# Loads by tiles at the start, a norm's factor moved behind the products, first tiles of layer norms written directly, and a last norm in pairs

## The chip, the cores and the metric

The kernel runs on one core of one Trainium2 chip. The metric is the device time of one execution in microseconds (us). About 0.2% of it is what a measurement of this kernel can tell from no change.

## The reference

Two residual blocks run one behind the other on one sequence of 256 tokens with 2048 features, in float32. The first ends each sub-layer in a layer norm, the second begins each layer with an rms norm, and a final rms norm ends it:

```python
def layer_norm(x, g, b):
    mu = jnp.mean(xf, axis=-1, keepdims=True)
    var = jnp.mean(jnp.square(xf - mu), axis=-1, keepdims=True)
    return (xf - mu) * lax.rsqrt(var + LN_EPS) * g + b
def rmsnorm(x, g):
    return xf * lax.rsqrt(jnp.mean(xf * xf, axis=-1, keepdims=True) + EPS) * g
# first block, two layers (short convolution mixer, then differential attention):
x = layer_norm(DEEPNORM_ALPHA * x + mix, ln_g[layer, 0], ln_b[layer, 0])
x = layer_norm(DEEPNORM_ALPHA * x + conv_ffn(x, ...), ln_g[layer, 1], ln_b[layer, 1])
# second block, layer 0: z = h @ w_in; dilated attention + gated linear attention
h = h + ab_layer(rmsnorm(h, norm_g[0]), ab_w_in[0], ...)
# second block, layer 1: z = h @ w_in; s5 scan + gated linear attention ("hgrn")
h = h + cd_layer(rmsnorm(h, norm_g[1]), cd_w_in[0], ...)
return rmsnorm(h, final_g)
```

All products with a weight matrix are of 2048, 1024 or 5632 rows of weights by up to 11264 columns.

## The kernel before, in words

Activations are held transposed: XA holds 16 tiles of 128 features by 256 tokens in float32. A factor that belongs to a feature is a column of numbers, one for each partition; a factor that belongs to a token (the root of a norm) is a row of 256 numbers, the same in all partitions.

Each float32 product is made of three bf16 products: a number is split into a high half (its bf16 rounding) and a low half (the bf16 rounding of what is left), and the kernel adds high by high, high by low and low by high. XH and XL are the halves of the activations, WS holds those of the weights. A chunk of weights is 512 rows by 512 columns (1 MB). It is loaded by SyncE into a ring WF of RF = 3 places (`load`, L437 to L443), ScalarE writes its high half (`hi`, L1070 to L1078), VectorE its low half (`lo`, L1566 to L1573), into a ring WS of RB = 5 places. ScalarE and VectorE do this LA = 3 chunks ahead of the chunk whose place in the program they are at. TensorE's `gemm` (L603) runs over the chunks of a group of 512 output columns: 4 tiles of input by 4 tiles of output by 3 products is 48 matmuls of 256 columns for each chunk, and counts the chunk on the semaphore s_mm. Two PSUM buffers PSG take turns between groups. All loops are unrolled.

Every engine has its own program in a fixed order, written by hand: a main line of gemms, and a list of side flows (`Side`). At fixed places (in `gemm`: after the second tile of a chunk, and twice or three times behind it) an engine takes one step of the flow that stands first. A flow's next step comes only when the engine's program reaches it, and an engine that waits in a step holds up all that stands behind it. The same flows exist on each engine, with equal counts of steps so that they meet.

At the start SyncE loads four groups of four tiles of the input (L447) and the first three chunks in turns, then constants and parameters (L450 to L452), then further chunks; GpSimd at once loads the first half chunk of a later matrix (`keep_load`, L495), for the halves of the last layer's weights that it writes to DRAM while the first block runs.

A layer norm (`layer_norm`, L1155 on ScalarE, L1680 on VectorE) works on pieces EAGER of 1, 1, 2, 4, 4 and 4 tiles: VectorE subtracts the mean (L1688) and multiplies by the reciprocal root (L1708), ScalarE applies gain and bias in place (L1166) and writes XH (L1170), VectorE writes XL (L1678). TensorE keeps running on dummy products (`fill`, 40 of them) until the first XL. The last layer norm (L = 3) works on four pieces of four tiles, and ScalarE writes squares (L1174) in place of XH; TensorE sums them (16 matmuls with the matrix ONE_D), then `rms_norm` (L1176, L1714) takes root and reciprocal (L1179, L1718), VectorE multiplies each tile by gain and factor into scratch (L1728), ScalarE and VectorE split it. Only then comes the first gemm of the second block ("kb"), then "qb" and "glow" (16 columns wide), and "vb".

The residual at the end of the second block's layer 0 ("ab_out") adds four groups of four tiles (L1672). The square of the last four (L1143), their sum on TensorE, root, reciprocal, products and halves stand between its last matmul and the first of "u". Behind "u" starts the side flow `s5` (L2158 to L2181 on VectorE, 16 rounds), while TensorE works on "fd", "qd" and "idd". The final norm does the same once more, with two scratch buffers for four stores.

Of the kernel before, what the change touches and what calls it, by code (L numbers as in the profile page):

```python
# [24 lines left out]
RF = 3  # L25
RB = 5
LA = 3
KEPT = 46
# [109 lines left out]
def weight_groups(A):  # L138
# [28 lines left out]
    add("kb", w, 3584)  # L167
    add("qb", w, 3072)
    add("glow", w, 5120, width=16, rows=[0])
# [8 lines left out]
    for name, col in (("u", 0), ("fd", 2048), ("qd", 1024), ("idd", 3072)):  # L178
        for j in range(2):
            add(name, w, col + 512 * j)  # L180
# [16 lines left out]
def two_block_model(nc, A, out):  # L197
    ctx = ExitStack()
    with ctx:
# [21 lines left out]
        ROOT = sb("ROOT", [128, 4])  # L221
# [6 lines left out]
        d_x = [sem(f"d_x{g}") for g in range(4)]  # L228
        d_w = [sem(f"d_w{i}") for i in range(RF)]
# [19 lines left out]
        s_msq, s_var, s_sqrt, s_nrm = (sem(n) for n in ("s_msq", "s_var", "s_sqrt", "s_nrm"))  # L249
# [19 lines left out]
        s_store = sem("s_store")  # L269
# [13 lines left out]
        def halves_there(i):  # L283

            if kept(i):
                return d_ws[i % RB], 16 * ((i - first_kept) // RB + 1)
            return s_lo, raw(i) + 1
# [52 lines left out]
        PIECES = len(EAGER)  # L340

        def x_ready(phase):

            if phase == 0:
                return [(s_xl, k // 4 + 1) for k in range(NT)]
            out_ = []
            for p, (_, n) in enumerate(EAGER):
                out_ += [(s_xl, 4 + PIECES * (phase - 1) + p + 1)] * n
# [68 lines left out]
        XO = [scr(R + 2048, 4, T), scr(R + 3072, 4, T)]  # L417
# [13 lines left out]
        def sync_program():  # L431
            def load(i):
# [8 lines left out]
                if r >= RF:  # L441
                    nc.sync.wait_ge(s_lo, r - RF + 1)
                nc.sync.dma_start(shaped(WF, r % RF, rows, g["width"]), src).then_inc(d_w[r % RF], 16)  # L443

            for g in range(4):
                src = A["xT"].rearrange("(t p) n -> p t n", p=128)[:, 4 * g:4 * g + 4, :]
                nc.sync.dma_start(tiles(g), src).then_inc(d_x[g], 16)  # L447
                if g < RF:
                    load(g)
# [3 lines left out]
            for i in range(RF, first_kept):  # L453
# [5 lines left out]
            for g in range(4):  # L459
                nc.sync.wait_ge(s_store, g + 1)  # L460
                nc.sync.dma_start(out_v[:, 4 * g:4 * g + 4, :], XO[g % 2]).then_inc(d_out[g % 2], 16)
            nc.sync.wait_ge(d_out[0], 32)
            nc.sync.wait_ge(d_out[1], 32)
# [3 lines left out]
        def gpsimd_program():  # L467
# [48 lines left out]

            keep_load(0)
# [70 lines left out]

        def tensor_program():
# [11 lines left out]
            def gemm(gi, xh, xl, ready=None, row_major=False, rate=1, before=None, tail=None):  # L603
# [6 lines left out]
                for c, k0 in enumerate(g["rows"]):  # L610
# [5 lines left out]
                    nc.tensor.wait_ge(*halves_there(i))  # L616
# [14 lines left out]
                    for kk in range(nk):  # L631
                        k = k0 // 128 + kk
                        if ready and ready[k] != seen:
                            seen = ready[k]
                            nc.tensor.wait_ge(*seen)
# [1708 lines left out]
```

## Time and profile before

| | |
|---|---|
| time, median of three (lowest, highest) | 3160.26 us (3158.15, 3163.94) |
| the profiled execution's own time | 3157.82 us |
| its span in the trace | 3156.5 us |
| TensorE matmul busy | 3056.5 us, 97%, 26094 instructions |
| VectorE busy | 2139.0 us, 68% |
| ScalarE busy | 1447.5 us, 46% |
| GpSimd busy | 671.9 us, 21% |
| mean granted TensorE clock | 0.993 |
| moved from and to HBM | 218 GB/s over the span |

Busy shares are averages over stages. A stretch of the trace tells more: a row gives its length, the busy time of PE, PEld (weight loads), DVE, ACT and POOL in it with their numbers of instructions, the mean granted TensorE clock (1.00 is the upper of its two levels, 2.4 GHz), the share of the DMA engines and what they moved. In rows of the timeline "[0.96 <-DVE XL L1678]" says that the engine was idle for 0.96 us before this instruction, and that what it waited for was VectorE's write of XL on line 1678. PE is TensorE, DVE is VectorE, ACT is ScalarE, POOL is GpSimd, SP is SyncE; SCR is a scratch tensor that many things share.

### The profile page before, as it was taken

To read this page: it belongs to the slowest core of one execution; us is meant where nothing else is said; L and a number is where in the kernel's file an instruction comes from. 1 tells how busy PE (TensorE), PEld (TensorE's weight loads), DVE (VectorE), ACT (ScalarE), POOL (GpSimd) and SP (SyncE) were. 2 spreads that over 40 slices of the span, in tenths; PEclk is the share of its full clock that TensorE was granted. 3 is DMA by queue.
4 is the path that set the end of the run, shared out by engine and by line. 5 is a ranking of instruction groups with operands and counts; after the bars stand their busy time and mean duration, and the time that the engine had idled before them with its cause. 6 is when DMAs were issued, how large, how long until landed. Compare 5 with 4: busy or idle time off the path is not lost. (4 is left out here: it accounts for less than half of the span.)

```text
span 3156.5 us, 58130 instructions
## 1 busy us (share of the span) xinstructions
PE 3056.5 (97%) x26094; PEld 2606.0 (83%) x26094; DVE 2139.0 (68%) x1978; ACT 1447.5 (46%) x1362; POOL 671.9 (21%) x752
## 2 busy tenths in 40 slices
PE   8999899999999999999999999999999999999987
PEld 7888788888888888568888888887686888776876
DVE  6777777777757566556767877665676555796654
ACT  4433554454434444564545555444554444113542
POOL 3655145454555200000210000000220000013300
PEclk9999999999999999999999999999999999999999
DMA  9888489888898554453766666753545455554342
GB/s 340 298 302 305 163 280 313 297 305 293 311 321 284 197 195 168 162 179 127 256 238 228 216 212 220 247 188 134 183 152 186 162 174 180 204 209 169 134 149 106
DMA packets 305785, 693.30 MB, mean 220 GB/s; under 512 B 16240, under 2 KB 20464, under 8 KB 299520
## 3 DMA queue, kind: packets, MB, share of 16 engines
q1 hardware_dynamic: 269952, 564.22, 51.9%
q0 software_dynamic: 35584, 125.36, 11.0%
q8 instruction: 205, 3.36, 0.4%
q14 instruction: 44, 0.36, 0.0%
HBM read 625.56 MB, written 63.96 MB: 218 GB/s over the span
## 5 line engine op out<-in xcount | busy, mean ns | idle before, releaser
L596 PE MATMUL PSG<-XH,WS 128*128 128x256 bf16 x11296 | 1876.9, 273 | 29.0 <-DVE WS L1573 14.1
L1573 DVE TENSOR_TENSOR WS<-WF,WS 128x2048 bf16<-128x2048 f32 (+1 forms) x487 | 1200.7, 2490 | 615.7 <-ACT WS L1078 615.4
L596 PE MATMUL PSG<-XL,WS 128*128 128x256 bf16 x5648 | 1543.7, 273 | 0.0
L596 PEld LDWEIGHTS PSG<-XH,WS 128*128 128x128 bf16 x11296 | 1108.3, 98 | 174.7 <-issue 37.3
L1078 ACT ACTIVATE WS<-WF 128x2048 bf16<-128x2048 f32 (+1 forms) x487 | 913.6, 1899 | 627.2 <-PE PSG L596 235.0
L596 PE MATMUL PSG<-SCR,WS 128*128 128x256 bf16 x6720 | 744.6, 273 | 3.6 <-DVE SCR L2094 3.6
L596 PEld LDWEIGHTS PSG<-SCR,WS 128*128 128x128 bf16 x6720 | 658.9, 98 | 85.6 <-issue 3.9
L596 PEld LDWEIGHTS PSG<-XL,WS 128*128 128x128 bf16 x5648 | 554.0, 98 | 67.1
L513 POOL TENSOR_TENSOR SCR<-SCR 128x1024 bf16<-128x1024 f32 x92 | 236.5, 2571 | 10.5 <-DMA weight_halves<-SCR 9.1
L596 PE MATMUL PSG<-WS,XH 128*128 128x512 bf16 x640 | 190.4, 379 | 0.0
L596 PE MATMUL PB<-SCR 128*128 128x128 f32 (+3 forms) x928 | 151.4, 327 | 21.5 <-issue 7.8
L596 PEld LDWEIGHTS PB<-SCR 128*128 128x128 f32 (+2 forms) x928 | 126.4, 191 | 42.1 <-issue 23.5
L1797 DVE SCALAR_TENSOR_TENSOR SCR<-PSG,PR,SCR 128x254 f32<-128x254 f32 (+1 forms) x352 | 142.4, 471 | 19.0 <-ACT SCR L1251 18.4
L499 POOL DMA_DIRECT2D SCR<-cd_w_in x80 | 58.0, 725 | 420.1 <-PE PSG L596 404.8
L596 PEld LDWEIGHTS PSG<-WS,XH 128*128 128x128 bf16 x640 | 62.1, 98 | 72.4 <-issue 2.7
L596 PE MATMUL PSG<-WS,XL 128*128 128x512 bf16 x320 | 121.3, 379 | 0.0
L1251 ACT ACTIVATE SCR<-PSG,PR 128x256 f32<-128x256 f32 x176 | 84.9, 562 | 70.0 <-PE PSG L596 69.9
L1099 ACT ACTIVATE SCR<-PSG 128x1024 f32<-128x1024 f32 x34 | 34.7, 1020 | 168.8 <-PE PSG L596 168.8
L508 POOL CAST SCR<-SCR 128x1024 bf16<-128x1024 f32 x92 | 106.7, 1160 | 3.5 <-PE PSG L596 3.4
L526 POOL DMA_DIRECT2D SCR<-s_cT_re x1 | 0.5, 544 | 435.3 <-DVE XL L1678 435.3
L542 POOL DMA_DIRECT2D s_rotation<-SCR x16 | 8.5, 532 | 382.3 <-ACT SCR L1353 382.3
L481 POOL TENSOR_TENSOR SCR<-SCR 128x128 f32<-128x128 f32 x84 | 42.5, 505 | 170.5 <-PE PB L596 117.5
(243 smaller groups left out, 1733.7 us busy)
## 6 DMA issues: line engine op xcount, KB each, us to landing
WF<-ffn_w_up SPq DMA_DIRECT2D x176, 1024.0 KB, 6.6
WF<-ffn_w_down SPq DMA_DIRECT2D x88, 1024.0 KB, 6.5
WF<-ab_w_in SPq DMA_DIRECT2D x56, 1024.0 KB, 5.2
WF<-a_w_in SPq DMA_DIRECT2D x48, 1024.0 KB, 8.3
weight_halves<-SCR POOLq DMA_DIRECT2D x184, 256.0 KB, 5.8
WS<-weight_halves SPq DMA_DIRECT2D x46, 1024.0 KB, 4.8
SCR<-cd_w_in POOLq DMA_DIRECT2D x80, 512.0 KB, 7.0
WF<-a_w_out SPq DMA_DIRECT2D x16, 1024.0 KB, 7.5
```

What stands on the lines that cost most here:

```text
L481: nc.gpsimd.tensor_tensor(to[:, :, 0:half], mid, src[:, :, 0:half], ALU.subtract)
L499: nc.gpsimd.dma_start(KW[n % 2], src).then_inc(d_keep[n % 2], 16)
L508: t = own.mark(nc.gpsimd.tensor_copy(KH, w))
L513: t = own.mark(nc.gpsimd.tensor_tensor(KL, w, KH, ALU.subtract))
L526: nc.gpsimd.dma_start(CT[i].rearrange("p a b -> p (a b)"), A[name]).then_inc(d_s5c, 16)
L542: nc.gpsimd.dma_start(CSD[n], TCS).then_inc(d_csst, 16)
L596: return nc.tensor.matmul(o, lhsT, rhs, start=start, stop=stop, skip_group_check=True)
L1078: act(shaped(WH, i % RB, rows, g["width"]), shaped(WF, r % RF, rows, g["width"]), ACT.Copy).then_inc(s_hi, 1)
L1099: act(dst, rowwise(ps) if row_major else ps[:, :, :], func, scale=scale).then_inc(s_evac[gi % 2], 1)
L1251: t = act(dst[:, n, :], ps[:, n, :], ACT.Identity, bias=pr("f_bias", 88 * l + f), scale=pr("f_conv", 264 * l + 176 + f))
L1573: tt(l, w, h, ALU.subtract).then_inc(s_lo, 1)
L1797: ins = stt(dst[:, n, sh:T], ps[:, n, 0:T - sh], pr("f_conv", 264 * l + 88 * tap + f), dst[:, n, sh:T], ALU.mult, ALU.add)
```

## The change

Five edits, in the programs of all engines.

1. Start. The first four tiles of the input and of the first chunk come as eight loads of one tile each, in turns; the next three chunks come as four loads each behind one load of four input tiles. ScalarE and VectorE split them tile by tile, TensorE waits tile by tile. Two further chunks come ahead of the constants. GpSimd's first load waits until TensorE has done two chunks.
2. `gemm` on TensorE. Where the input tiles become ready one by one (s_xl), it waits for XH alone, does the 8 matmuls that read XH, then waits for XL and does the 4 that read it.
3. Layer norms 0 to 2: for tiles 0 and 1 ScalarE writes XH from the normalised tile with gain and bias at once; VectorE computes the same in float32 into SUMS, subtracts XH and has XL. XA of the two tiles is written behind that.
4. Rms norms of the second block. The gain of a feature goes into XH and XL (`weighted_high`, `weighted_low`), without the factor of the token. The first groups' results are multiplied by it on VectorE (`factored`: kb, glow, qb; u). While the last of these groups runs, XH and XL are rewritten with gain and factor (`scaled`, `scaled_high`) for the groups behind. Layer norm 3 works on pieces EAGER and leaves weighted halves; squares and sums of the first rms norm become side flows in kb. For "u" and "fd" the rows of weights come in the order 1024, 1536, 0, 512, so that the first chunk needs tiles 8 to 11, which ab_out finishes early.
5. Final norm. ScalarE multiplies by the gain into XW while cd_out1 still runs; the last group is added and squared in two pairs of tiles; then factor times XW: groups 0, 2 and 3 on VectorE, group 1 on GpSimd; four stores from four places.

The diff's core (left out: counts of semaphores, and the final part of ScalarE, which mirrors what stands here):

```diff
@@ sync_program
+            for k in range(4):
+                nc.sync.dma_start(XA[:, k, :], xt[:, k, :]).then_inc(d_tile[k], 16)
+                load_tile(0, k)
+            for i in range(1, FIRST):
+                nc.sync.dma_start(tiles(i), xt[:, 4 * i:4 * i + 4, :]).then_inc(d_x[i], 16)
+                for k in range(4):
+                    load_tile(i, k)
+            load(FIRST)
+            load(FIRST + 1)
@@ gpsimd_program
+            nc.gpsimd.wait_ge(s_mm, 2)
             keep_load(0)
...
+            nc.gpsimd.wait_ge(s_rr, 1)
+            nc.gpsimd.wait_ge(s_xw, 2)
+            nc.gpsimd.tensor_tensor(four(XW, 1), four(XW, 1), bc(STAT[:, 3, :], 4), ALU.mult).then_inc(s_store_g, 1)
@@ tensor_program
+                        if ready and ready[k] and ready[k][0] is s_xl:
+                            if ready[k] != seen:
+                                nc.tensor.wait_ge(s_xh, ready[k][1])
+                            for o, first, ab in sums:
+                                mm(o, *ab[0], first, False)
+                                mm(o, *ab[2], False, False)
+                            if ready[k] != seen:
+                                seen = ready[k]
+                                nc.tensor.wait_ge(*seen)
+                            for o, first, ab in sums:
+                                last = mm(o, *ab[1], False, sp)
...
-            for g in range(4):
-                nc.tensor.wait_ge(s_sq, 20 + g + 1)
-                sum_tiles(1, SQF[g % 2], g == 0, g == 3).then_inc(s_tile, 1)
-            fill(32)
+            def rms_sums():
+                yield from idle(7)
+                sum_features(24, 1, True, False)
+                sum_features(25, 1, False, False)
+                yield
+                yield
+                sum_features(26, 1, False, False)
+                sum_features(27, 1, False, True)
+                yield
@@ vector_program
+            def weighted_low(k, p, a, n):
+                nc.vector.wait_ge(s_xh, X_RMS[k] + p + 1)
+                for i in range(a, a + n):
+                    t = stt(XL[:, i, :], XA[:, i, :], pr("norm", 16 * k + i), XH[:, i, :], ALU.mult, ALU.subtract)
+                t.then_inc(s_xl, 1)
...
+                    if L < 3 and p < 2:
+                        nc.vector.wait_ge(s_nrm, PIECES * L + p + 1)
+                        ts(SUMS[:, p, :], XA[:, a, :], pr("ln_g", 16 * L + a), pr("ln_b", 16 * L + a),
+                           ALU.mult, ALU.add).then_inc(s_pre, 1)
+                        nc.vector.wait_ge(s_pre, 2 * L + p + 1)
+                        low_half(p, phase, a, 1, SUMS[:, p:p + 1, :])
+                    elif p and (L == 3 or p > 2):
+                        low(p - 1)
...
+            def scaled(k, p, a, gi, XN):
+                for i in range(4):
+                    t = stt(XN[p % 2][:, i, :], XA[:, a + i, :], pr("norm", 16 * k + a + i), STAT[:, 3, :],
+                            ALU.mult, ALU.mult)
+                t.then_inc(s_nrm, 1)
+                nc.vector.wait_ge(s_xh, X_SCALED[k] + p + 1)
+                nc.vector.wait_ge(s_mm, groups[gi]["first"] + p + 1)
+                tt(four(XL, a // 4), XN[p % 2], four(XH, a // 4), ALU.subtract).then_inc(s_xl, 1)
+            def factored(gi, dst, scale=1.0):
+                nc.vector.wait_ge(s_mm, done(gi))
+                stt(dst, PSG[gi % 2][:, :, :], scale, bc(STAT[:, 3, :], 4), ALU.mult, ALU.mult).then_inc(
+                    s_evac[gi % 2], 1)
+            def rms_first(gi):
+                for g in range(4):
+                    nc.vector.wait_ge(s_sq, 20 + g + 1)
+                    add_tiles(24 + g, SQF[g % 2])
+                    if g < 2:
+                        yield
+                yield from idle(8)
+                rms_factor(0)
+                yield from idle(5)
+                for p in range(4):
+                    yield from idle(3)
+                    scaled(0, p, 4 * p, gi, XN0)
...
+            for g in (0, 2, 3):
+                nc.vector.wait_ge(s_xw, g + 1)
+                tt(four(XW, g), four(XW, g), bc(rr, 4), ALU.mult).then_inc(s_store, 1)
```

Where `rms_sums` ends up on TensorE: the row before the first matmul of kb, and those before and after its fourth chunk. Before, the sums (16 of ONE_D) and the dummy products (32) stood ahead of kb:

```order
L596 MATMUL PB<-ONE_D 128x256 x40
L596 MATMUL PB<-SCR,ONE_D 128x256 x16
L596 MATMUL PB<-ONE_D 128x256 x32
L596 MATMUL PSG<-XH,WS 128x256
L596 MATMUL PSG<-XL,WS 128x256
```

Now the last tile of kb's third chunk, then two of the sums, two tiles of the fourth chunk, the other two sums (each reads a SUMS that VectorE's TENSOR_REDUCE writes):

```order
L645 MATMUL PSG<-XH,WS 128x256 x8
L645 MATMUL PSG<-XL,WS 128x256 x4
L645 MATMUL PB<-SUMS,ONE_D 128x256 x2
L645 MATMUL PSG<-XH,WS 128x256 x8
L645 MATMUL PSG<-XL,WS 128x256 x4
L645 MATMUL PSG<-XH,WS 128x256 x8
L645 MATMUL PSG<-XL,WS 128x256 x4
L645 MATMUL PB<-SUMS,ONE_D 128x256 x2
```

The 16 sums of squares of whole tiles have become 4 sums of one tile each, inside kb, behind what VectorE adds up.

On VectorE, at the same place, before (WS is the low half of a weight chunk; L1708 the last product of layer norm 3):

```order
L1708 TENSOR_TENSOR XA<-XA,STAT 128x1024
L1718 RECIPROCAL STAT<-STAT 128x256
L1728 SCALAR_TENSOR_TENSOR SCR<-XA,PR,STAT 128x256 x2
L1678 TENSOR_TENSOR XL<-SCR,XH 128x256
```

and now:

```order
L1894 TENSOR_TENSOR XA<-XA,STAT 128x1024
L1854 SCALAR_TENSOR_TENSOR XL<-XA,PR,XH 128x256 x8
L1746 TENSOR_TENSOR WS<-WF,WS 128x2048
L1766 TENSOR_REDUCE SUMS<-SCR 128x256 x4
L1746 TENSOR_TENSOR WS<-WF,WS 128x256
L1746 TENSOR_TENSOR WS<-WF,WS 128x2048 x2
L1908 RECIPROCAL STAT<-STAT 128x256
L1923 SCALAR_TENSOR_TENSOR SCR<-PSG,STAT 128x1024
```

The halves of layer norm 3, one weight chunk, and then four reductions in a row stand ahead of the reciprocal, and the result of kb leaves PSUM on VectorE.

On VectorE at the end of "u", before (L2158 is the first instruction of the side flow s5):

```order
L1573 TENSOR_TENSOR WS<-WF,WS 128x2048 x5
L2158 TENSOR_TENSOR SCR<-PB,SCR 128x1024
L2159 TENSOR_TENSOR SCR<-PB,SCR 128x1024
L2161 TENSOR_TENSOR SCR<-SCR 128x512
```

and now:

```order
L1919 TENSOR_TENSOR XL<-SCR,XH 128x1024
L1923 SCALAR_TENSOR_TENSOR SCR<-PSG,STAT 128x1024
L1914 SCALAR_TENSOR_TENSOR SCR<-XA,PR,STAT 128x256 x4
L1919 TENSOR_TENSOR XL<-SCR,XH 128x1024
L2386 TENSOR_TENSOR SCR<-PB,SCR 128x1024
```

The result of the second group of u and the last four scaled tiles have moved in ahead of s5's first instruction, which is now L2386.

## Rows read from the trace of the kernel before

**Rows 1.** Page, first part: busy us, share of the span, instructions.
```profile
PE 3056.5 (97%) x26094; PEld 2606.0 (83%) x26094; DVE 2139.0 (68%) x1978; ACT 1447.5 (46%) x1362; POOL 671.9 (21%) x752
```
**Rows 2.** Waits of TensorE over the span: for whom, us, times, longest.
```profile
PE PSG L596 <- DVE XL L1678: 11.7, 13, 1.2
```
**Rows 3.** Stretches: from:to, length, busy us (instructions) by engine, clock, DMA, GB/s.
```profile
0.00:13.20 13.20, 0.00 (x0) 0.00 (x0) 3.59 (x3) 5.20 (x4) 1.60 (x9) 1.00 0.88 311
359.80:373.00 13.20, 10.01 (x90) 8.31 (x88) 12.00 (x17) 8.76 (x17) 0.00 (x0) 1.00 0.01 2
2182.80:2212.20 29.40, 22.82 (x153) 18.41 (x151) 20.97 (x28) 16.75 (x27) 0.51 (x1) 0.94 0.01 2
2228.00:2254.00 26.00, 26.00 (x239) 22.77 (x238) 10.03 (x6) 9.77 (x7) 0.00 (x0) 1.00 0.60 204
2643.90:2658.80 14.90, 11.28 (x91) 9.15 (x89) 10.70 (x19) 6.37 (x8) 0.00 (x0) 1.00 0.00 0
2699.00:2872.00 173.00, 162.54 (x1138) 120.61 (x1135) 165.04 (x178) 31.07 (x58) 17.58 (x33) 0.98 0.58 206
3137.10:3156.50 19.40, 3.71 (x9) 2.50 (x8) 9.49 (x18) 2.81 (x3) 0.00 (x0) 0.65 0.31 108
```
**Rows 4.** Timeline of the start: start us, us, engine, line, what, count [idle <-releaser].
```profile
4.37 1.06 ACT L1222 ACTIVATE XH<-XA 128x1024 bf16<-128x1024 f32 x1 [2.35 <-DMA XA<-xT]
...
13.23 0.37 PE L596 MATMUL PSG<-XH,WS 128*128 128x256 bf16 x1 [13.23 <-DVE WS L1573]
...
31.00 0.28 PE L596 MATMUL PSG<-XH,WS 128*128 128x256 bf16 x1 [0.35 <-DVE WS L1573]
```
**Rows 5.** Page, DMA issues: count, KB each, median us to landing.
```profile
SCR<-s_bT_re POOLq DMA_DIRECT2D x8, 64.0 KB, 2.9
...
out<-SCR SPq DMA_DIRECT2D x4, 512.0 KB, 3.0
```
**Rows 6.** Timeline of layer norm 0.
```profile
357.07 0.69 DVE L1655 TENSOR_TENSOR XA<-XA,PSG 128x512 f32<-128x512 f32 x1 [2.73 <-PE PSG L596]
...
358.78 1.03 PE L596 MATMUL PB<-SCR,ONE_D 128*128 128x256 f32 x4
...
365.13 0.27 PE L596 MATMUL PSG<-XH,WS 128*128 128x256 bf16 x1 [0.96 <-DVE XL L1678]
...
372.93 0.27 PE L596 MATMUL PSG<-XH,WS 128*128 128x256 bf16 x1 [1.15 <-DVE XL L1678]
```
**Rows 7.** Single lines over the span: count, ns minimum/median/maximum.
```profile
L1166 ACT ACTIVATE XA<-XA,PR x64: 582/586/603, 363.5 to 2198.2; 128x256 f32<-128x256 f32 x64
...
L1593 DVE TENSOR_REDUCE SUMS<-SCR x18: 1880/1933/1973, 328.1 to 3128.6; 128x256 f32<-128x1024 f32 x18
...
L1728 DVE SCALAR_TENSOR_TENSOR SCR<-XA,PR,STAT x48: 476/479/486, 2204.3 to 3153.0; 128x256 f32<-128x256 f32 x48
```
**Rows 8.** Timeline from layer norm 3 to the end of kb.
```profile
2180.12 0.69 DVE L1655 TENSOR_TENSOR XA<-XA,PSG 128x512 f32<-128x512 f32 x1 [2.73 <-PE PSG L596]
...
2190.78 5.35 PE L596 MATMUL PB<-SCR,ONE_D 128*128 128x256 f32 x16 [3.56 <-ACT SCR L1174]
...
2228.14 1.02 ACT L1099 ACTIVATE SCR<-PSG 128x1024 f32<-128x1024 f32 x1 [1.70 <-PE PSG L596]
```
**Rows 9.** Timeline from the second rms norm to s5.
```profile
2646.52 1.99 PE L596 MATMUL PB<-SCR,ONE_D 128*128 128x256 f32 x8 [2.41 <-ACT SCR L1143]
...
2695.68 1.02 ACT L1099 ACTIVATE SCR<-PSG 128x1024 f32<-128x1024 f32 x1 [13.68 <-PE PSG L596]
...
2699.37 1.22 DVE L2158 TENSOR_TENSOR SCR<-PB,SCR 128x1024 f32<-128x1024 f32 x1 [15.05 <-PE PB L596]
```
**Rows 10.** Timeline: VectorE in the final norm; VectorE and GpSimd side by side.
```profile
3143.76 1.75 DVE L1718 RECIPROCAL STAT<-STAT 128x256 f32<-128x256 f32 x1 [5.37 <-ACT STAT L1179]
...
47.29 10.18 DVE L1573 TENSOR_TENSOR WS<-WF,WS 128x2048 bf16<-128x2048 f32 x3 [2.48 <-ACT WS L1078]
...
49.84 3.27 POOL L513 TENSOR_TENSOR SCR<-SCR 128x1024 bf16<-128x1024 f32 x1
```

More of the change, by code:

```diff
@@ L167, in weight_groups @@
     add("kb", w, 3584)
+    add("glow", w, 5120, width=16, rows=[0])
     add("qb", w, 3072)
-    add("glow", w, 5120, width=16, rows=[0])
     for name, col in (("vb", 4096), ("ka", 1024), ("qa", 0), ("va", 2048)):
@@ L179, in weight_groups @@
         for j in range(2):
-            add(name, w, col + 512 * j)
+            add(name, w, col + 512 * j, rows=(1024, 1536, 0, 512) if name in ("u", "fd") else None)
     for j in (2, 3, 0):
@@ new lines, in gemm @@
+                        if ready and ready[k] and ready[k][0] is s_xl:
[9 more added lines that the diff above has]
+                                last = mm(o, *ab[1], False, sp)
+                        else:
+                            if ready and ready[k] != seen:
+                                seen = ready[k]
+                                if seen:
+                                    nc.tensor.wait_ge(*seen)
+                            for o, first, ab in sums:
+                                for n in range(3):
+                                    last = mm(o, *ab[n], first and n == 0, sp and n == 2)
@@ L1185, in head_norm, with rms_second @@
+            def rms_second(gi):
+                yield
+                yield
+                nc.scalar.wait_ge(s_tile, 9)
+                rms_root(1)
+                yield from idle(10)
+                for p, a in enumerate(LATE):
+                    yield from idle(3)
+                    scaled_high(1, p, a, gi, XN1)
             def head_norm(n, nv, eps, OF, OQ, pv, of_free):
@@ L1511, in scalar_program @@
             act(SM1[:, 0:16], SM1[:, 0:16], ACT.Exp).then_inc(s_game, 1)
-            for j, gi in enumerate(stage["u"]):
-                keep(gi, four(U, j), 3)
+            side.add(rms_second(stage["u"][1]))
+            for gi in stage["u"]:
+                gemm(gi, rate=3)
             s5_flow = side.add(s5())
@@ L1735, in reduce_angle, with rms_second @@
+            def rms_second(gi):
+                yield from idle(3)
+                rms_factor(1)
+                yield from idle(9)
+                for p, a in enumerate(LATE):
+                    yield from idle(3)
+                    scaled(1, p, a, gi, XN1)
             def reduce_angle(dst, src, tmp):
@@ L2135, in vector_program @@
                      before=lambda c: side.until(gated_g if c < 2 else gated_d))
-            rms_norm(1, lambda k: pr("norm", 16 + k), XN1, 5)
+            side.drain()
+            for p in range(1, 4):
+                weighted_low(1, p, LATE[p], 4)
             def s5():
@@ L2221, in vector_program @@
             lb_ready = own.mark(ts(OM, LB, -1.0, 1.0, ALU.mult, ALU.add))
-            for gi in stage["u"]:
+            side.add(rms_second(stage["u"][1]))
+            for j, gi in enumerate(stage["u"]):
                 gemm(gi, rate=3)
+                factored(gi, four(U, j))
             s5_flow = side.add(s5())
```

356 lines of the change are left out of this document (240 added, 116 removed).

## The prediction

> **What bounds the kernel now.** I read the page's shares first: TensorE is busy 97% of the span, VectorE 68% [rows 1]. So an edit is worth what it takes from the stretches in which TensorE does no product of the reference. I then looked for those with the view by stretches [rows 3]: the first 13.2 us (no matmul at all), 359.8 to 373 (layer norm 0, with two twins), 2182.8 to 2212.2 (layer norm 3 and the first rms norm), 2643.9 to 2658.8 (the second) and the last 19.4 us. Elsewhere TensorE has no gap to give: in 2228 to 2254 it is busy 26.00 us of 26.00 with 239 matmuls, 0.109 us each, so 12 matmuls of an input tile take 1.31 us and a chunk's 48 take 5.2 us. The second thing to see is 2699 to 2872: VectorE is busy 165.0 of 173 us there. In this stretch it sets the pace, not TensorE.
>
> All sums are made against the profiled execution (3157.8 us); the median of the three runs is 2.4 us above it.
>
> **Start.** TensorE's first matmul comes at 13.23 us, and it waits again at 31.00, ahead of chunk 3 [rows 4]. The first load of 512 KB is there at 4.37 [rows 4]; loads of 64 KB and stores of 512 KB take 2.9 and 3.0 us [rows 5], so a load of one tile takes about 3 us from its issue, and the first pair, issued by 1.7, is there at about 4.6. Halves of one weight tile are 512 columns on ScalarE and on VectorE, 0.6 and 0.7 us by the 1.06 for 1024 columns: first matmul at 5.8. From there on three chunks take what they take now, 31.00 - 0.35 - 13.23 = 17.4 us, and chunk 3 starts at 23.2. Is it there? The first four chunks and the input are 6 MB; at the 311 GB/s of the first stretch [rows 3] that is 19.3 us, and the constants, 1.8 MB, stand behind it now. Each pair of tiles is 384 KB, 1.23 us, just under a tile's 1.31 us. Gain 7.8 us; between 5 (TensorE waits at some tiles) and 8.6.
>
> The Trainium skill speaks against this edit: in "DMA: Bandwidth & Descriptors", section "Rules for kernel authors", it asks for 1 MiB or more in a DMA and for coalescing small ones, and "Anatomy of one DMA" gives each a fixed 2.0 us. If that cost added up from load to load, 23 loads at 2.0 us and their bytes, an estimate by that page of 2.6 us each, would end at 60 us. The trace shows 311 GB/s while several loads are in flight, so the fixed part lies side by side; I keep the rule as a rival.
>
> **Layer norms 0 to 2.** From the last sum at 359.8 to the first matmul at 365.13 and to tile 4 at 372.93 [rows 6]: tile 4 would be at 365.05 if nothing were waited for, so 7.9 us are lost, and what sets them is the chain to tile 4, not to tile 0. For tile 0 two instructions leave the chain and XH alone is enough: about 1 us earlier. But VectorE gets two further instructions ahead of the piece of tiles 4 to 7 (0.3 us each) and waits for each XH in between, and its low half of tiles 2 and 3 now stands behind two instructions of 1.22 us. By this the XL of tiles 4 to 7 comes 0.5 us later; 8 matmuls on XH (0.87 us) go ahead of it. Left: 0.4 us, three times 1.2 us. Between -0.5 and 1.0 each; the XL waits now add up to 11.7 us over all norms [rows 2].
>
> **Layer norm 3 and first rms norm.** Layer norm 3 can now be laid over layer norm 0: the same instruction is at 357.07 and at 2180.12 [rows 6, 8], 1823.05 later. First matmul of kb at about 2187.7. A piece of four tiles costs ScalarE four in-place products (586 ns each, one every 0.52 [rows 7]) and four weighted ones, 4.1 us, and VectorE 1.22 + 1.22 and four weighted low halves like L1728 (479 ns, one every 0.4), 4.1 us. Both are under TensorE's 5.2, so only the first such piece is waited for: tile 7 ends at 2201.8, the third chunk at 2207.0. ScalarE's last XH is written at 2204.0. Now the added wait. Behind the third chunk TensorE meets the first two sums. VectorE must first have the low half of a weight chunk (high half on ScalarE until 2205.9, low half until 2208.2; 1.9 and 2.3 us, twice the 1024-column ones) and then reduces, 1.93 us each [rows 7]: 2210.1 and 2212.0. TensorE waits 5.0 us. Two tiles later the other two sums, ready at 2213.9 and 2215.9, cost 0.9. The rest of kb ends at 2218.9, where it is 2228.1 now [rows 8]: 9.2 us gained. Behind a wait like this the granted clock falls to its lower level, 1.2 GHz, for a time (mean 0.94 in this stretch [rows 3]): 16 passes of sums took 5.35 us after 3.56 us of idling [rows 8], 8 took 1.99 after 2.41 [rows 9], so 1.4 us are lost. Term: 7.8 us. Upper end 15.1, if neither wait exists; lower end 3, if VectorE is 5 us later still. After that: kb leaves PSUM by 2223.8 and glow ends at 2224.2, so qb starts in time, by 0.4 us; the waits of scaled halves for TensorE hold up VectorE's weight chunks, but these are three ahead, 15.7 us, against 5.4 us for a half and the next chunk. Costed at nothing.
>
> **Second rms norm.** 2643.9 to 2658.8 holds 91 matmuls [rows 3]: 8 of the sum, 32 dummies, 51 real ones (5.6 us). 14.9 - 5.6 = 9.3 us are not used, of which the 2.0 of the sum stay [rows 9]. Tiles 8 to 11 have halves before ab_out ends; 12 to 15 get theirs within addition 1.2, four high halves 2.0 and four low ones 1.7, 4.9 us, just inside the first chunk's 5.2. Gain 7.3. But s5 starts later against u's end: now 2699.37 - 2695.68 = 3.7 us [rows 9]; after, 1.22 for the result, four products 1.7, XH 1.06, XL 1.22 and gaps, 5.4 us. As VectorE is full for the next 173 us, this 1.7 comes back at the end of s5. Term 5.6, between 3 and 7.3.
>
> **End.** From the last group's addition at 3137.16, 19.3 us. After: half an addition and half a square (0.69 and 0.63 by layer norm 0's pairs), four products with the gain (2.1) ahead of the root on ScalarE, root 0.5: 3.9 us. The sums, 2.74 us after the addition in layer norm 0 [rows 6], lie under that. Reciprocal 1.75 [rows 10]: 5.7. Then three products of 1.22 on VectorE, beside one on GpSimd. Side by side they are slow: three VectorE instructions, about 2.3 each alone, took 10.18 while one of GpSimd took 3.27 [rows 10], 3.3 us more. I take 2.8 more: the last product ends at 12.2, and a store takes 3.0 [rows 5]: 15.2. Gain 4.1; up to 6.9 without the conflict, 3 with a further one.
>
> **Sum.** 7.8 + 1.2 + 7.8 + 5.6 + 4.1 = 26.5 us: 3131.3 against the profiled execution, 3134 against the median.
>
> **Rivals.**
> All waits go: VectorE has the reductions ready when TensorE comes, s5's start is absorbed, GpSimd and VectorE do not meet. 7.8 + 1.2 + 15.1 + 7.3 + 6.9 = 38.3: 3122. For it, VectorE's 68%; against it, the order in which the four reductions stand behind the norm, and 165 of 173.
> VectorE gives less: start 5, layer norms 0, first rms norm 3, second 5, end 3.5: 16.5, 3144. For it, the added work (16 weighted and 16 scaled products, 8 low halves, results) lies where VectorE is late already; against it, weights are three chunks ahead.
> The small loads do not overlap. Place: the first 23 loads. Price: 2.9 us each [rows 5] makes 0.7 + 67 + 3 = 71 us for the end of chunk 3, now 36.2: 34.5 us lost where 7.8 were gained, 3176, slower than before. It decides from 2.2 us a load on: the other terms are worth 18.7, so chunk 3 may end at 54.9 = 0.7 + 23 x 2.2 + 3. Against it: 311 GB/s with several loads in flight. By the figures of the Trainium skill's page a load is 2.6 us and the time would be 3169.
>
> **Chances.** Forecast 0.58 (own range 3126 to 3141), all waits go 0.14, VectorE gives less 0.24, loads do not overlap 0.04. The range 3121 to 3146 holds the first and most of the next two. 0.2% is 6.3 us, what a measurement can tell from no change: faster 0.94, same 0.02 (an end of the third case), slower 0.04.
>
> **What would show it.** The first matmul near 5.8, with waits under 1 us behind it, and chunk 3 near 23; tile 4 of layer norms 0 to 2 within 0.5 us of 15.9 us behind L1655's twin; in kb a wait of TensorE for SUMS of 3 to 5 us, and 1 us at the next pair; no idle time between ab_out and u; s5's first instruction 5.4 us behind u's end and VectorE full from there; GpSimd's last product stretched beyond 2.2 us and the last store 15 us behind the last addition. The forecast is wrong if kb waits for weights, if the wait for SUMS is missing, or if TensorE's other waits grow by more than 3 us.

## The result, and the profile of the changed kernel

| | before | after |
|---|---|---|
| median (lowest, highest), us | 3162.99 (3158.15, 3163.94) | 3146.78 (3144.75, 3148.96) |
| profiled execution's own time | 3157.82 | 3144.75 |
| its span | 3156.5 | 3143.4 |

The changed kernel is 16.2 us faster: the ratio is 0.9955, 95% interval 0.9944 to 0.9965. Forecast were 26.5 us less, and the range ended at 3146, just below the measured time. The two profiled executions lie closer together, 13.1 us: that of the kernel before was faster than all five timed ones, that of the changed kernel as fast as the fastest. So the ways below add up to 13.1, not to 16.2. The shares of the page hardly move against [rows 1]:

```profile
PE 3047.8 (97%) x26006; PEld 2593.7 (83%) x26006; DVE 2167.4 (69%) x2028; ACT 1465.1 (47%) x1418; POOL 680.8 (22%) x753
```

To see where the time went I took marks, instructions that stand in both kernels, and compared the time from each to the next (the way between them). L1828 is the twin of L1655, the last half addition ahead of each layer norm:

| way, us | before | after | gained | forecast |
|---|---|---|---|---|
| start to the last half addition ahead of layer norm 0 | 357.07 | 357.32 | -0.3 | 7.8 |
| from there to that of layer norm 1 | 713.44 | 713.10 | 0.3 | 0.4 |
| to that of layer norm 2 | 402.96 | 404.69 | -1.7 | 0.4 |
| to that of layer norm 3 | 706.65 | 707.44 | -0.8 | 0.4 |
| to the last addition of ab_out | 464.04 | 459.19 | 4.9 | 7.8 |
| to the first instruction of s5 | 55.21 | 48.72 | 6.5 | 5.6 |
| to the third group's addition in cd_out1 | 426.88 | 426.33 | 0.6 | 0 |
| to the end | 30.25 | 26.61 | 3.6 | 4.1 |

The start is the first row to read. TensorE's timeline of the changed kernel, where [rows 4] had 13.23 and 31.00:

```profile
5.67 1.86 PE L645 MATMUL PSG<-XH,WS 128*128 128x256 bf16 x8 [5.67 <-DVE WS L1963]
14.07 1.05 PE L645 MATMUL PSG<-XH,WS 128*128 128x256 bf16 x8 [1.70 <-DVE WS L1963]
44.73 0.40 PE L645 MATMUL PSG<-XH,WS 128*128 128x256 bf16 x1 [4.29 <-DVE WS L1746]
```

The first matmul comes at 5.67, as forecast (5.8). But ahead of chunk 6, at 44.73, stands a wait of 4.29 us that was not there before, and its price is more than its length. By stretches (columns as in [rows 3]):

```profile
0.00:10.00 10.00, 4.33 (x28) 3.35 (x29) 3.81 (x8) 5.14 (x9) 0.73 (x8) 1.00 0.78 245
30.00:40.00 10.00, 10.00 (x94) 8.96 (x93) 3.08 (x1) 1.74 (x2) 6.11 (x5) 1.00 1.03 375
40.00:50.00 10.00, 5.71 (x33) 4.02 (x31) 8.70 (x3) 6.00 (x4) 6.17 (x5) 0.66 0.94 333
```

From 40 to 50 TensorE does 33 matmuls where the kernel before did 94, and the granted clock is 0.66: behind the wait it falls to its lower level. Up to 20 us the changed kernel was 57 matmuls ahead (105 against 48); up to 50 us it is 326 against 325 by such stretches. The DMA share is 1.03 from 30 to 40, when the load of chunk 6 is under way. Two things make the chunk late. Its load, issued at 24.36, is there only when ScalarE can start at 39.36; and VectorE's low half takes 3.38 us, beside a cast of GpSimd, where it takes 2.29 otherwise:

```profile
39.36 1.91 ACT L1169 ACTIVATE WS<-WF 128x2048 bf16<-128x2048 f32 x1 [8.26 <-DMA WF<-a_w_in]
41.30 3.38 DVE L1746 TENSOR_TENSOR WS<-WF,WS 128x2048 bf16<-128x2048 f32 x1 [7.08 <-ACT WS L1169]
41.47 1.05 POOL L552 CAST SCR<-SCR 128x1024 bf16<-128x1024 f32 x1
```

Layer norm 0, for [rows 6]: tile 4 waits at 372.71, 15.4 us behind the twin at 357.32 (15.9 before). But its products on XL follow 0.3 us late, so the tile is done only 0.2 us earlier.

```profile
368.87 1.05 PE L645 MATMUL PSG<-XH,WS 128*128 128x256 bf16 x8 [1.49 <-ACT XH L1279]
372.71 1.03 PE L645 MATMUL PSG<-XH,WS 128*128 128x256 bf16 x8 [0.76 <-ACT XH L1279]
394.23 0.58 PE L645 MATMUL PB<-SCR,ONE 128*128 128x2 f32 x2 [5.22 <-DVE SCR L2044]
```

First rms norm, for [rows 8]: the first two sums wait 0.73 and 1.13 us in this trace, the next pair doesn't, and glow begins (kb is at its end) 38.1 us behind the twin at 2182.55, where kb's end was 48.0 behind it before. The third line is the first of glow, the fourth a wait in vb. The profile names no releaser for it; VectorE was still at weight halves then. It was costed at nothing:

```profile
2211.84 0.70 PE L645 MATMUL PB<-SUMS,ONE_D 128*128 128x256 f32 x2 [0.73 <-DVE SUMS L1766]
2213.67 0.70 PE L645 MATMUL PB<-SUMS,ONE_D 128*128 128x256 f32 x2 [1.13 <-DVE SUMS L1766]
2220.67 0.28 PE L645 MATMUL PSG<-XH,WS 128*16 128x256 bf16 x1
2272.10 1.02 PE L645 MATMUL PSG<-WS,XH 128*128 128x512 bf16 x4 [2.21 <-issue]
```

Second rms norm, for [rows 9]: no idle time of TensorE between the last addition of ab_out and u's end; u's last result (second line) leaves PSUM 43.65 us behind the addition (51.52 before), and s5 starts 5.07 us behind that (3.69 before), 48.7 us behind the addition.

```profile
2641.74 1.23 DVE L1847 TENSOR_TENSOR XA<-PSG,XA 128x1024 f32<-128x1024 f32 x1 [6.19 <-PE PSG L645]
2685.39 1.23 DVE L1923 SCALAR_TENSOR_TENSOR SCR<-PSG,STAT 128x1024 f32<-128x1024 f32 x1 [2.87 <-PE PSG L645]
2690.46 1.22 DVE L2386 TENSOR_TENSOR SCR<-PB,SCR 128x1024 f32<-128x1024 f32 x1
```

The end, for [rows 10]: half addition, reciprocal, three products beside one of GpSimd. From the half addition's start to the end it is 15.7 us (forecast 15.2).

```profile
3127.71 0.69 DVE L2524 TENSOR_TENSOR XA<-PSG,XA 128x512 f32<-128x512 f32 x1 [1.93 <-PE PSG L645]
3131.05 1.75 DVE L2527 RECIPROCAL STAT<-STAT 128x256 f32<-128x256 f32 x1 [2.65 <-ACT STAT L1729]
3132.84 5.64 DVE L2531 TENSOR_TENSOR SCR<-SCR,STAT 128x1024 f32<-128x1024 f32 x3
3132.88 3.38 POOL L636 TENSOR_TENSOR SCR<-SCR,STAT 128x1024 f32<-128x1024 f32 x1 [155.34 <-DVE STAT L2527]
```

### The profile page after: what moved, and what is told of

It is laid out like the page before. It is cut to its first block and busy times, and to the rows that moved or that the text cites. A ratio compares the mean times of both kernels' runs of the same rounds, so it can differ in the third digit from the quotient of the medians.

```text
span 3143.4 us, 58119 instructions
## 1 busy us (share of the span) xinstructions
PE 3047.8 (97%) x26006; PEld 2593.7 (83%) x26006; DVE 2167.4 (69%) x2028; ACT 1465.1 (47%) x1418; POOL 680.8 (22%) x753
## 5 line engine op out<-in xcount | busy, mean ns | idle before, releaser
L645 PE MATMUL PSG<-XH,WS 128*128 128x256 bf16 x11296 | 1846.5, 274 | 24.9 <-DVE WS L1963 7.4
L645 PE MATMUL PSG<-XL,WS 128*128 128x256 bf16 x5648 | 1490.4, 274 | 1.8 <-DVE XL L1854 1.1
```

Source lines behind the costliest of these rows:

```text
L645: return nc.tensor.matmul(o, lhsT, rhs, start=start, stop=stop, skip_group_check=True)
```

## The experiments

### The start: where did 7.8 us go?

Theory A said bytes: the DMA engines are full, and what is moved ahead makes something else late. Its rivals: B, chunk 6's place in the ring of loads comes free too late, or C, the gain is there and is lost elsewhere. First the edit alone, then the changed kernel without it.

**start_only**: the kernel before with the loads, halves and first load of GpSimd of the new start.

```diff
-            for g in range(4):
-                nc.sync.dma_start(tiles(g), ...).then_inc(d_x[g], 16)
-                if g < RF:
-                    load(g)
+            for k in range(4):
+                nc.sync.dma_start(XA[:, k, :], xt[:, k, :]).then_inc(d_tile[k], 16)
+                load_tile(0, k)
...
```

> The kernel before with the new start alone (loads by tiles, the order of the first loads, GpSimd's first load after TensorE's second chunk). Theory A, bytes: the DMA engines are full until about 60 us, and the new order moves the wait of TensorE from the first 13 us to chunk 6 (about 4.3 us of waiting near 44.7 and about 2 us of a lower clock): within 1.5 us of the kernel before. Theory B, the ring: the wait at chunk 6 comes from its place in the ring coming free at 24 us; same time as by A. Theory C, the gain of 7.8 us is there and is lost in the other parts of the change: 6 to 8 us faster than before.

Measured: 3161.73 us, ratio 0.9999 (0.9990 to 1.0008). The edit alone is worth nothing. TensorE waits at other chunks than in the changed kernel, 6.3 us in all up to 330 us (6.0 there, and the clock falls there too):

```profile
31.19 0.28 PE L620 MATMUL PSG<-XH,WS 128*128 128x256 bf16 x1 [1.88 <-DVE WS L1609]
43.77 0.28 PE L620 MATMUL PSG<-XH,WS 128*128 128x256 bf16 x1 [1.92 <-DVE WS L1609]
93.50 0.28 PE L620 MATMUL PSG<-XH,WS 128*128 128x256 bf16 x1 [2.40 <-DVE WS L1609]
```

**old_start**: the changed kernel with four loads of 512 KB of input and whole chunks in the old order, whole chunks split.

```diff
-                load_tile(0, k)
...
+            for g in range(4):
+                nc.sync.dma_start(tiles(g), xt[:, 4 * g:4 * g + 4, :]).then_inc(d_x[g], 16)
+                if g < RF:
+                    load_first(g)
```

> The changed kernel with the old start (old sizes and order of the first loads, whole chunks split, GpSimd's first load at once). Theories A and B: the same time as the changed kernel within 1.5 us, 3145 to 3148, with the first matmul near 13.2 us and no wait near 45. Theory C: 6 to 8 us slower than the changed kernel, 3153 to 3155.

Measured: 3145.25 us, 0.9950 (0.9937 to 0.9964), no slower than the changed kernel; first matmul at 13.12, no wait near 45, and the addition ahead of layer norm 0 at 356.95. Theory C is out. Both runs leave A and B.

**consts_late**: constants, parameters and positions behind chunk 7.

```diff
-            load(FIRST)
-            load(FIRST + 1)
+            for i in range(FIRST, FIRST + 4):
+                load(i)
             nc.sync.dma_start(CN[:, :], A["consts"]).then_inc(d_in, 16)
```

> The changed kernel with constants, parameters and positions (2 MB) behind the loads of chunks 6 and 7. Theory A, bytes: chunk 6 lands some 5 us earlier, no wait of TensorE at chunk 6, a smaller one of 0 to 3 us at chunks 8 to 10 or at the first use of the constants near 45: 3 to 7 us faster than the changed kernel, 3140 to 3144. Theory B, the ring: no change at chunk 6, 3147 within 1.5 us.

Measured: 3145.16 us, 0.9948 (0.9935 to 0.9960). The load of chunk 6 is issued at 24.29 (24.36 in the changed kernel), and ScalarE can start on it at 32.18 (39.36). So its place in the ring did not hold it up, what stood ahead of it did: theory B is out.

```profile
32.18 1.91 ACT L1169 ACTIVATE WS<-WF 128x2048 bf16<-128x2048 f32 x1 [0.66 <-DMA WF<-a_w_in]
```

But the time isn't there either: TensorE waits 0.73 at 30.67, 1.15 at 52.95, 0.75 at 59.10 and, here too, at 93:

```profile
93.19 0.28 PE L645 MATMUL PSG<-XH,WS 128*128 128x256 bf16 x1 [2.47 <-DVE WS L1746]
```

The addition ahead of layer norm 0 came at 356.36. Where TensorE waits is not set by the order of the loads alone. The run end_vec below has the changed kernel's start word for word and waits at these places, and not at chunk 6:

```profile
31.34 0.28 PE L636 MATMUL PSG<-XH,WS 128*128 128x256 bf16 x1 [2.06 <-DVE WS L1737]
93.44 0.28 PE L636 MATMUL PSG<-XH,WS 128*128 128x256 bf16 x1 [2.41 <-DVE WS L1737]
```

In the four traces with this start unchanged beside the one above (again, end_vec, sums_later, no_direct) the addition comes at 356.3 to 358.3. The places change, the loss stays: a matter of all the bytes, not of one load. So the 3 to 7 us I expected by A were wrong as well: I had moved bytes behind chunk 7 and forgotten, again, that they are still to be moved ahead of the chunks that follow.

**keep_late**: GpSimd's first 28 half chunks (512 KB loaded and 512 KB stored for each) 8 chunks later, its first load too (in each of the runs named keep the wait ahead of the first load moves along).

```diff
-                return 4 + 2 * n if n < 28 else 67 + 2 * (n - 28)
+                return 12 + 2 * n if n < 28 else 67 + 2 * (n - 28)
```

> The changed kernel with every one of GpSimd's first 28 half chunks (load, split, two stores) begun 8 chunks of TensorE later. Theory A, bytes: some 1 to 1.5 MB less ahead of chunk 6, its load lands 3 to 4 us earlier, the wait of 4.3 us at 44.7 shrinks to 0 to 1.5: 3 to 6 us faster than the changed kernel, 3141 to 3144. Theory B, the ring: no change at chunk 6, 3147 within 1.5 us.

Measured: 3145.93 us, 0.9951 (0.9938 to 0.9963): no gain against the changed kernel. Yet up to 330 us the expected one is all there: behind 6 us TensorE waits 0.17 us. Then comes this, a wait that was 1.84 us:

```profile
333.64 1.22 PE L645 MATMUL PB<-SUMS,ONE_D 128*128 128x256 f32 x2 [3.80 <-DVE SUMS L1766]
327.51 4.28 DVE L1746 TENSOR_TENSOR WS<-WF,WS 128x2048 bf16<-128x2048 f32 x1 [1.79 <-ACT WS L1169]
327.49 2.14 POOL L557 TENSOR_TENSOR SCR<-SCR 128x1024 bf16<-128x1024 f32 x1
```

The low half of a weight chunk took VectorE 4.28 us, beside a subtraction of GpSimd that began 0.02 us earlier. The same instruction takes 2.29 with GpSimd idle:

```profile
327.67 2.29 DVE L1746 TENSOR_TENSOR WS<-WF,WS 128x2048 bf16<-128x2048 f32 x1 [1.79 <-ACT WS L1169]
```

(this row is of keep_split, below). The 2 us between them are GpSimd's 2.14. The reduction behind it comes 2 us later, TensorE waits, the clock falls (0.91 over 320 to 357, 1.00 before). Ahead of layer norm 0 no more than 3 us of the gain are left (354.28), and new waits of 1.79 and 2.12 in and behind the norm take these (the wait behind them is 4.95, 5.22 in the changed kernel): 717.7 us to the next mark, not 713 to 714. So GpSimd's work, moved to this place, is in VectorE's way; the new mechanism had to be tested.

**keep_slow** and **keep_behind**: the 92 half chunks spread evenly from chunk 30 on, or all behind layer norm 0.

```diff
-                return 4 + 2 * n if n < 28 else 67 + 2 * (n - 28)
+                return 30 + int(1.79 * n)      # keep_slow
+                return 66 + int(1.39 * n)      # keep_behind
```

> The changed kernel with GpSimd's half chunks spread evenly from TensorE's chunk 30 to 193 (one every 1.79 chunks). Theory A, bytes: no wait for weights until 160 us, the addition ahead of layer norm 0 at 350 to 353 us, and about 315 GB/s from 160 to 1010 us with few waits: 3 to 6 us faster than the changed kernel, 3141 to 3144. Theory B, not bytes: 356 to 357.5, and 3147.

> The changed kernel with all of GpSimd's 92 half chunks moved behind layer norm 0 (one every 1.39 chunks of TensorE from chunk 66 on). Theory A, bytes: until layer norm 0 the weights need only 200 GB/s, so the gain of the start stays: the last half addition ahead of layer norm 0 comes at 349 to 351 us (357.3 now), no wait for weights behind 15 us. Behind it 300 GB/s become 340 to 350, and TensorE may wait for weights there, 0 to 8 us. Theory B, not bytes: the addition stays at 356 to 357.5.

keep_slow: 3146.14 us, 0.9953 (0.9941 to 0.9966). As in keep_late: no wait from 15 to 330 us, the addition at 354.31 behind a wait of 3.21 for SUMS, 717.9 to the next mark. My 3 to 6 us did not come.
keep_behind: 3204.79 us, 1.0137 (1.0123 to 1.0150). Half of it is what A asked for: the addition ahead of layer norm 0 came at 351.12, 6.2 us earlier. The rest is a price I had not thought of: GpSimd isn't done when the attention begins, and TensorE stands for 43.47 us up to 1149.47. ScalarE's program waits there for GpSimd's last store, which is issued at 1142.39, and with it wait the high halves of all further weights:

```profile
1145.11 1.91 ACT L1169 ACTIVATE WS<-WF 128x2048 bf16<-128x2048 f32 x1 [41.85 <-DMA weight_halves<-SCR]
```

Behind the norm GpSimd is in VectorE's way here too; a product of 128 by 1 that takes 0.15 us in the kernel before:

```profile
390.43 2.08 DVE L2043 TENSOR_TENSOR SCR<-PR 128x1 f32<-128x1 f32 x1
```

**keep_split**: both bounds kept in mind. GpSimd starts 8 chunks later, stops at chunk 58 as in the changed kernel, and does the four that are left afterwards by a slightly faster pace.

```diff
-                return 4 + 2 * n if n < 28 else 67 + 2 * (n - 28)
+                return 12 + 2 * n if n < 24 else 67 + int(1.85 * (n - 24))
```

> The changed kernel with GpSimd's half chunks begun 8 chunks of TensorE later, but none in the last four groups before layer norm 0 and in the norm itself (24 of them until chunk 58, the others from chunk 67 on, one every 1.85 chunks). Theory A, two bounds: the gain of the start is held until 330 us once GpSimd's transfers are away from the first 60 us, and was lost in the runs before because GpSimd's products then lay beside layer norm 0, where they slow VectorE: the addition ahead of layer norm 0 at 350 to 351.5 us (357.3 in the changed kernel), 5 to 7 us faster, 3140 to 3142. Theory B, the gain is taken back by something in the stage of the first layer whatever GpSimd does: the addition at 354 or later, 3144 or more.

Measured: 3140.68 us, 0.9933 (0.9921 to 0.9946), 6 us faster than the changed kernel. No wait from 15 to 330 us, and:

```profile
350.65 0.69 DVE L1828 TENSOR_TENSOR XA<-XA,PSG 128x512 f32<-128x512 f32 x1 [2.73 <-PE PSG L645]
```

6.7 us earlier than in the changed kernel, and 714.1 to the next mark. This settles the start: the gain is real and needs GpSimd's work out of the first 60 us, but not beside layer norm 0. The move takes away transfers and instructions at once, and no run parts them. At chunk 6 the rows do: ScalarE can start 4.15 us earlier (35.21, not 39.36), and the low half takes 2.29 us, not 3.38. So about four fifths are bytes. For the old start this move has nothing to give: TensorE waits 0.35 us there from 13 to 330 us.

```profile
35.21 1.91 ACT L1169 ACTIVATE WS<-WF 128x2048 bf16<-128x2048 f32 x1 [5.71 <-DMA WF<-a_w_in]
```

### The layer norms

**no_direct**: layer norms 0 to 2 as before.

```diff
-                    if L < 3 and p < 2:
-                        act(XH[:, a, :], XA[:, a, :], ACT.Identity, bias=..., scale=...).then_inc(s_xh, 1)
...
-                        if ready and ready[k] and ready[k][0] is s_xl:
+                        if ready and ready[k] and ready[k][0] is s_xl and not X0 < ready[k][1] <= X0 + 3 * PIECES:
```

> The changed kernel with layer norms 0 to 2 written as before (no direct first tiles, and TensorE takes their products in the old order). Theory A: the direct tiles cost more than they give, since the four traces with them show the way from layer norm 2 to 3 at 707.4 us against 706.65 before, and from 0 to 1 about 1 us longer where the lower clock is equal: 1.5 to 2.5 us faster than the changed kernel, 3144.5, with 706.65 and 713.4 us between the norms. Theory B: they gain the 1.2 us forecast and these differences are the clock: 1 us slower than the changed kernel, 3148.

Measured: 3142.11 us, 0.9938 (0.9926 to 0.9951). From norm 2 to 3 it is 706.66 us; every trace with the direct tiles has 707.41 to 707.44, every one without them 706.62 to 706.66. From norm 1 to 2 there is no difference where the clock is equal (402.97). From norm 0 to 1, where the fall of the clock near 394 is of one size, it is 713.1 to 713.9 without and 714.0 to 714.6 with them (three and six traces, those left out in which GpSimd's work stands beside the norm); where the fall is half as long, it is 712.4 and 713.1. So the edit costs about 0.8 us each behind norms 0 and 2, 1.6 together, where 1.2 were forecast as a gain. The run's time is 4 to 5 us below the changed kernel's; what goes beyond 1.6 is not explained by these ways. What it wins at tile 4, 0.2 us, is overtaken by what VectorE does later: behind norm 2 TensorE waits 0.99 and 0.19 us for a weight chunk where it waited 0.52, behind norm 0 it waits 5.22 us for L2044 where it waited 4.43 for its twin L1823. That VectorE's added instructions are the reason is read from this order, no run tests it alone.

### The first rms norm and the clock

**again**: the changed kernel, for a second trace.

> The changed kernel once more, for a second trace of it. Theory A, the places where the granted clock falls behind a wait differ from execution to execution: of the falls near 1394 and 2563 us (1.6 and 3.6 us) at least one is missing or another one is there, with equal waits. Theory B, they belong to the order of the work: all the same places and sizes. Time 3145 to 3148 by both.

Measured: 3146.16 us, 0.9950 (0.9936 to 0.9963). TensorE idles 3.23 us near 1393.7 in each of these three. Behind it, in the kernel before, in the changed one and in its second trace (from:to, length, PE busy, clock, DMA share, GB/s):

```profile
1395.00:1400.00 5.00, 5.00 (x49) 1.00 0.21 28
```

```profile
1395.00:1400.00 5.00, 5.00 (x35) 0.74 0.16 28
```

```profile
1395.00:1400.00 5.00, 5.00 (x48) 1.00 0.10 21
```

The same program, the same wait, and 35 matmuls or 48. So the 1.7 us that the changed kernel lost on the way from norm 1 to 2 are no effect of the change. The same holds for the row of ab_out: the way takes 454.5 to 461.6 us in eleven traces with the new rms norm (sums_later, below, has another), and 464.0 and 466.7 in the two without it. What differs between the eleven are above all falls of the clock behind equal waits: with half of the time at the lower level taken off, an estimate from the granted clock, they are 450.6 to 452.8, and the two 459.8 and 460.6, some 8 us more. Up to kb's end it is 38.1 to 40.9 us from the twin in the eleven (48.0 before), a gain of 7.1 to 9.9 us; by the forecast, 7.8, it would be 40.2. The waits for the first two sums are 2.38 and 1.13 us in most traces, 3.5 together; in two, the one above among them, the clock had already fallen in the norm, TensorE came later and waited 1.9.

**sums_later**: are these 3.5 us to be had?

```diff
-                yield from idle(7)
+                yield from idle(9)
                 sum_features(24, 1, True, False)
                 sum_features(25, 1, False, False)
                 yield
-                yield
                 sum_features(26, 1, False, False)
```

> The changed kernel with TensorE's two pairs of sums of the first rms norm one step of two tiles later each (behind the 14th and the 16th input tile of kb). Theory A: VectorE's first two reductions are there before TensorE comes, the last two 1 us after it; 3.5 us of waits (2.4 and 1.1 in five of six traces) become 1 to 1.5, and root and reciprocal still come before qb needs kb's place: 2 to 2.5 us faster than the changed kernel where the clock is equal, 3144 to 3145. Theory B: root and reciprocal come too late and glow or qb waits for as much: no change, 3147.

Measured: 3147.49 us, 0.9953 (0.9941 to 0.9966): theory B. kb ends 35.6 us behind the twin, the waits in kb behind the third chunk shrink to 0.59 (weights) and 0.46 (SUMS), and then qb waits 1.62 us for kb's result and vb 2.32 us for weights (0.41 in the second trace of the changed kernel). The way to ab_out takes 460.1 us, no less than before. This fits VectorE's row of work, reductions, root, results, weight halves, as the bound there, which TensorE can't get ahead of.

### The end, and all together

**end_vec**: all four last products on VectorE.

```diff
-            nc.gpsimd.tensor_tensor(four(XW, 1), four(XW, 1), bc(STAT[:, 3, :], 4), ALU.mult).then_inc(s_store_g, 1)
...
-            for g in (0, 2, 3):
+            for g in (0, 1, 2, 3):
```

> The changed kernel with all four products of the final norm on VectorE and none on GpSimd. Theory A, the two engines slow each other (three products took 5.64 us, 1.88 each, beside one of GpSimd of 3.38): alone a product takes 1.22, four take 4.9, and the way from the third group's last addition to the end is 0.5 to 0.8 us shorter than 26.61 us. Theory B, 1.88 us is what these products take by themselves: four take 7.5, and the way is 1.9 us longer.

Measured: 3144.90 us, 0.9947 (0.9933 to 0.9960); 1.8 us is too little to be told in the time. The way from the third group's addition to the end tells it: 24.9 us (26.6 to 26.7 in the ten traces with GpSimd's product).

```profile
3136.40 4.63 DVE L2522 TENSOR_TENSOR SCR<-SCR,STAT 128x1024 f32<-128x1024 f32 x4
```

Four products alone take 1.0 us less than three beside GpSimd's. The rest of the 1.8 us is mostly the last store, done 4.2 us behind the last product where it was 4.9 (the stores come in another order too, and which of the two does it is open). Theory A, with more than it said.

**best**: keep_split, no_direct and end_vec in one kernel.

> The changed kernel with the three edits that the runs speak for: GpSimd's half chunks as in keep_split, layer norms 0 to 2 written as before, all four products of the final norm on VectorE. By theory A 6 + 2 + 1.8 us faster than the changed kernel: 3136 to 3138. By theory B 3.8: 3142 to 3143.

Measured: 3133.22 us, 0.9913 (0.9899 to 0.9926), 28.5 us less than the kernel before and faster than both. The additions ahead of the norms come at 350.21, 1063.28, 1467.93 and 2174.56, the end 24.88 us behind the third group.

## Why the prediction was wrong, step by step

- **Start, the step that failed**: "Chunk 3 starts at 23.2. Is it there?" was the right question, asked of the wrong chunk. Chunk 3 did come in time, though its last load is there at 22.4 us and not at 19.3. But the constants, 1.8 MB, did not vanish by standing behind it, and the DMA engines are as full behind 13 us as ahead of it: in the kernel before 286 to 390 GB/s in each 10 us from 10 to 70, a DMA share of 0.86 to 1.07, of which GpSimd's half chunks are 1 MB every two chunks. The sum should have gone on until the transfers had slack. Measured for the term: 0 in place of 7.8 (ratio 0.9999). The prediction had named the sign, waits under 1 us behind the first matmul, and the trace has 1.70 and 4.29. The rival "VectorE gives less" had 5 for the start, too much as well. That its sum, 16.5, is what was measured is luck: it had 0 for the layer norms (-1.6), 3 for the first rms norm (8) and 5 for the second (6.5).
- **The small loads**: the rival of the loads that don't overlap is out, 356.70 us to the first norm where it wanted some 34 us more. In the first 10 us the new order moved 219 to 247 GB/s where the old one moved 287. But 0.52 MB of those were GpSimd's load, which now comes later; without it the old order moved 235:

```profile
q1 hardware_dynamic: 1699, 2.35, 67.4%
q0 software_dynamic: 144, 0.52, 14.4%
```

These lines are of the kernel before, 0 to 10 us (packets, MB, share of the DMA engines); the first is SyncE's loads, the second GpSimd's. From 10 to 20 us, when GpSimd's queue moves nothing in either order, it is 366 to 381 against 390. The Trainium skill's rule of large DMAs ("DMA: Bandwidth & Descriptors", "Rules for kernel authors") can show in no more than that, 2 to 6% of the rate, and not as a price for each load. The 2.0 us that the prediction takes from "Anatomy of one DMA" stand there for the path of loads that GpSimd issues; the 23 loads are SyncE's.

- **Layer norms 0 to 2**: forecast 1.2, measured -1.6. The chain to tile 4 was read rightly, the 0.4 us for each was 0.2, and the mistake was to end the term there: by the order of the rows, VectorE's two further instructions were paid for at what it does next, behind norms 0 and 2; norm 1 shows no loss.
- **First rms norm**: 7.8 forecast; 7.1 to 9.9 up to kb's end. The wait of 5.0 us for the first pair is 3.5, and the 0.9 at the next pair isn't there. The lower clock, which I had put behind that wait (1.4 us), falls in the waits of the norm ahead of it in the trace shown (34 matmuls from 2200 to 2205); in the other ten traces it falls at that wait, as forecast, and costs 1.7 us in six and 3.4 in four, by the granted clock. "Costed at nothing" for what follows holds in nearly all traces (vb waits 0.4 to 0.5), and not where TensorE comes early (2.2).
- **Second rms norm**: 5.6 forecast, 6.5 measured, equal within 0.01 us in all traces with the edit. The gain of 7.3 and the later start of s5 were both right in kind. By the rows u ends 7.9 us earlier and s5 starts 1.4 later behind it, where 7.3 and 1.7 were forecast. That s5 passes the gain on is shown: its first and last rounds are 162.3 to 162.5 us apart with and without the edit, but for one trace with 163.2.
- **End**: 4.1 forecast, 3.6 measured. The reciprocal was done 5.1 us behind the last half addition, not 5.7. The conflict costs 2.2 (5.64 against three times 1.16), not 2.8: the 3.3 us read from [rows 10] held a cast of GpSimd too, 1.05 us at 47.93, which those rows don't show. The last store took 4.9, not 3.0. Three terms were off, and two of them covered part of the third.
- **The sum**: 0 - 1.6 + 8 + 6.5 + 3.6 is 16.5, against 16.2 between the medians (the 8 is the estimate over the traces at equal clock, 7.3 as they stand). The 10 us missing are the start, 7.8, and the layer norms, 2.8; the other terms were right within 1 us.

## What to carry to other kernels

Loads put behind others at a start are late somewhere further on: go on with the sum of bytes, all queues in it, to the first stretch with DMA share to spare, before a gain is booked. Work moved in time on GpSimd must be looked at twice, for its bytes and for the VectorE instructions it then stands beside. And a term is read off between two marks that both traces have, over several traces, since one pair of traces alone made a gain of some 8 us look like 5.

## What was not expected of the hardware

- An instruction of GpSimd costs VectorE about its own full length: 4.28 us for 2.29 beside a subtraction of 2.14, 2.08 for 0.15, and 3.38 for 2.29 beside a cast, with one input, of 1.05. In the final norm three products took 5.64 us beside one of GpSimd, four took 4.63 alone. The Trainium skill says it so ("Trainium Architecture — The Big Picture", "What this means for kernel authors": "it's an exclusive lock (not a bandwidth split)"), and the traces agree.
- Behind one and the same wait of 3.23 us the granted clock fell to the lower level in one execution of the changed kernel (35 matmuls in 5 us) and stayed at the upper one in another (48). Over eleven traces a stretch of 460 us differed by 7 us, above all by such falls.
